# A two-block transformer kernel: the memory's values projected token by token

**Profile.** The page is one execution under the profiler, slowest core; times in us unless marked ns, Lnnn a source line. Parts: engine busy times, 40 slices in busy tenths (PEclk is TensorE's granted clock), DMA queues, the critical chain, the costliest instruction groups (busy, mean ns, idle before and its releaser), DMA issues.

```text
span 3432.3 us, 42280 instructions
## 1 busy us (share of the span) xinstructions
PE 3352.2 (98%) x15606; PEld 2750.1 (80%) x15606; DVE 1964.1 (57%) x2692; ACT 1334.2 (39%) x1893; POOL 214.5 (6%) x174
## 2 busy tenths in 40 slices
PE   8999999999999999999999999999999999999998
PEld 6877777888888888877778888888888777888887
DVE  5777766564446545678654544454446985454444
ACT  4455434332224342445544322332224565442223
POOL 1000000000000000036100000000000650000000
PEclk9999999999999999999999999999999999999999
DMA  4333332233333333222222333333332222123332
GB/s 142 99 86 87 95 93 92 86 114 98 99 98 88 97 98 98 85 81 87 74 86 62 94 92 96 92 104 98 98 92 87 86 87 74 65 83 96 93 94 85
DMA packets 426827, 314.26 MB, mean 92 GB/s; under 512 B 17512, under 2 KB 423456, under 8 KB 426672
## 3 DMA queue, kind: packets, MB, share of 16 engines
q1 hardware_dynamic: 423344, 302.29, 29.5%
q0 software_dynamic: 2896, 8.49, 0.8%
q10 hardware_dynamic: 432, 1.38, 0.1%
HBM read 309.99 MB, written 2.13 MB: 91 GB/s over the span
## 4 chain that ended last, share of the span: by engine, by line
PE 87%; DVE 8%; ACT 2%; issue 2%; DMA 0%; ACTq 0%; DVEq 0%; SPq 0%
PE G L725 76%; PE G L898 2%; DVE w_lo L1983 2%; PE G L879 1%; DVE arena L1832 1%; ACT w_hi L1256 1%; DVE small L1831 1%; PE B L714 1%; PE G L664 1%; PE B L643 1%; PE B L615 1%; PE G L917 1%; PE G L932 1%; PE B L575 0%; PE B L999 0%
## 5 line engine op out<-in xcount | busy, mean ns | idle before, releaser
L1256 ACT ACTIVATE w_hi<-raw 128x1024 fp32r<-128x1024 f32 x579 | 613.8, 1060 | 1472.7 <-PE G L725 1412.5
L1983 DVE TENSOR_TENSOR w_lo<-raw,w_hi 128x1024 fp32r<-128x1024 f32 x580 | 720.8, 1243 | 673.9 <-ACT w_hi L1256 671.1
L725 PE MATMUL G<-y_hi,w_hi 128*128 128x512 f32 x2320 | 915.2, 394 | 10.6 <-DVE w_lo L1983 9.8
L725 PE MATMUL G<-y_hi,w_lo 128*128 128x512 f32 x2320 | 903.5, 389 | 0.0
L725 PE MATMUL G<-y_lo,w_hi 128*128 128x512 f32 x2320 | 903.1, 389 | 0.0
L725 PE MATMUL G<-xn_hi,w_hi 128*128 128x512 f32 x1808 | 710.3, 393 | 9.5 <-DVE w_lo L1983 5.0
L725 PE MATMUL G<-xn_hi,w_lo 128*128 128x512 f32 x1808 | 703.9, 389 | 0.0
L725 PE MATMUL G<-xn_lo,w_hi 128*128 128x512 f32 x1808 | 703.6, 389 | 0.0
L725 PEld LDWEIGHTS G<-y_hi,w_hi 128*128 128x128 f32 x2320 | 435.6, 188 | 112.5 <-issue 16.2
L725 PEld LDWEIGHTS G<-y_lo,w_hi 128*128 128x128 f32 x2320 | 435.7, 188 | 93.1 <-issue 4.6
L725 PEld LDWEIGHTS G<-y_hi,w_lo 128*128 128x128 f32 x2320 | 435.5, 188 | 91.5
(11 more groups left out here) (435 smaller groups left out, 3103.7 us busy)
## 6 DMA issues: line engine op xcount, KB each, us to landing
raw<-in_w_in SPq DMA_DIRECT2D x128, 512.0 KB, 4.5
raw<-in_ffn_w_gate SPq DMA_DIRECT2D x88, 512.0 KB, 4.0
raw<-in_ffn_w_up SPq DMA_DIRECT2D x88, 512.0 KB, 5.2
raw<-in_ffn_w_down SPq DMA_DIRECT2D x64, 512.0 KB, 4.0
raw<-in_w_mlp_up SPq DMA_DIRECT2D x32, 512.0 KB, 4.6
raw<-in_w_mlp_down SPq DMA_DIRECT2D x32, 512.0 KB, 4.3
raw<-in_xa_wkv SPq DMA_DIRECT2D x32, 512.0 KB, 4.4
raw<-in_w_out SPq DMA_DIRECT2D x24, 512.0 KB, 4.0
```

The source lines that it names most:

```text
L725: m = pe.matmul(bank[:, 0:n], a[:, k, kt, :], b[:, kt * S:kt * S + n], start=(kt == tiles[0] and t == 0), stop=(kt == tiles[-1] and t == 2))
L1256: act.activation(w_hi[:, k], raw[:, 1 - q, :, k * P:(k + 1) * P], ACT.Copy).then_inc(s_whi, 1)
L1983: dve.tensor_tensor(w_lo[:, k], raw[:, 1 - q, :, k * P:(k + 1) * P], w_hi[:, k].bitcast(F32), ALU.subtract)\
```

**Starting point.**

| | us |
|---|---|
| median of 3 runs | 3432.53 (3431.17 to 3432.73) |
| the profiled execution, its own time | 3434.43 |
| its span in the trace | 3432.3 |
| PE busy | 3352.2 (98%) |
| DVE busy | 1964.1 (57%) |
| ACT busy | 1334.2 (39%) |
| mean granted TensorE clock | 0.996 of full |

**Computes.**

```python
def memory_cross_attention(h, mem_n, wq, wkv, wo):
    bsz, seq, _ = h.shape
    m = mem_n.shape[1]                                   # 256
    q = (h @ wq).reshape(bsz, seq, XA_HEADS, XA_DIM)     # 4 heads of 256
    k, v = jnp.split(mem_n @ wkv, 2, axis=-1)
    k = k.reshape(bsz, m, XA_HEADS, XA_DIM)
    v = v.reshape(bsz, m, XA_HEADS, XA_DIM)
    s = jnp.einsum('bshd,bmhd->bhsm', q, k).astype(jnp.float32) * (XA_DIM ** -0.5)
    p = jax.nn.softmax(s, axis=-1).astype(v.dtype)
    o = jnp.einsum('bhsm,bmhd->bshd', p, v).reshape(bsz, seq, D_MODEL)
    return o @ wo
```

**Change tried.** The value pairs (`BY_TOKEN`) are multiplied the other way round: the memory's normed tokens are the stationary operand (128 tokens by 128 of the contraction), the weights move (256 columns), and the result has the tokens on its partitions, as `xv` wants it. A pair's half k is now a half of the contraction, 4 tiles by all 256 columns, for the conversions too (`raw_part`, `weights_part`). The half panel x takes weight half k and token tile x % 2; `G[0]` and `G[1]` each collect over both values of k, so that `G[0]` is complete after the third half panel of a pair and `G[1]` after the fourth. ACT evacuates `G[0]` in the step of that third half panel, one later step than before, and straight into `xv`. The 16 turns, the four copies by DVE and PE's waits for them go; `xv` moves to the place of `xvt`.

```diff
@@ -82,6 +82,7 @@
     _at += _n
 TOTAL = _at
 COL["both_gains"] = 112
+BY_TOKEN = [P0[f"{_n}{_l}"] + _i for _n in ("xv",) for _l in range(2) for _i in range(NPAIR[f"{_n}{_l}"])]
 BANK = {}
 ROUND = 12582912.0
 PI = 3.1415925
@@ -323,8 +324,7 @@
 
         xq = arena[:, 6 * T:14 * T]
         xk = arena[:, 17 * T:21 * T]
-        xvt = arena[:, 22 * T:26 * T]
-        xv = at(33 * T, 2, D)
+        xv = at(22 * T, 2, D)
         xp = [at(26 * T + i * MEM, MEM) for i in range(2)]
         xpt = [at((27 + 2 * i) * T, 2, S) for i in range(2)]
 
@@ -406,6 +406,13 @@
         kv_pause = (19, 20)
         last_selection = {i: n for n, i in enumerate((-2, -1, 1, 2, 3, 4, 5, 7, 8, 9, 11, 12, 13, 15, 16, 18))}
 
+        def raw_part(n, k):
+            part = raw[:, n % 2, 4 * k:4 * k + 4, :] if n in BY_TOKEN else raw[:, n % 2, :, k * P:(k + 1) * P]
+            return part.rearrange("p a b -> p (a b)") if n in BY_TOKEN else part
+
+        def weights_part(w, n, k):
+            return w[:, k].rearrange("p a b -> p (a b)") if n in BY_TOKEN else w[:, k]
+
         def load_x(eng, t):
 
             eng.dma_start(x_in[:, t, :], A["x"][0, t * P:(t + 1) * P, :]).then_inc(s_x[t], 16)
@@ -655,7 +662,6 @@
                 if i >= 0:
 
                     x, b = cross_steps[i]
-                    pe.wait_ge(xa_v.sem, xa_v.at("xv", l, 6))
                     pe.wait_ge(xa_a.sem, xa_a.at("pt", l, i))
                     for d in range(2):
                         if b == 0:
@@ -868,10 +874,24 @@
                 if x % 2 == 0:
                     if k == 0 and i + P0[name] > P0[f"xk{l}"]:
                         pe.wait_ge(kv_a.sem, kv_a.at("out", l, x // 2 - 2))
-                    else:
+                    elif name[1] == "k":
                         pe.wait_ge(s_free, n)
                     pe.wait_ge(s_wlo, 2 * n + k + 1)
                 hi, lo = normed_for(name)
+                if name[1] == "v":
+                    m_ = x % 2
+                    if k == 0 and m_:
+                        pe.wait_ge(s_free, n)
+                    for kt in range(4 * k, 4 * k + 4):
+                        tokens = slice(kt * S + m_ * P, kt * S + (m_ + 1) * P)
+                        for t, (a, b) in enumerate(((hi, w_hi), (hi, w_lo), (lo, w_hi))):
+                            m = pe.matmul(G[m_][:, 0:256], a[:, tokens], weights_part(b, n, k)[:, kt % 4 * 256:kt % 4 * 256 + 256],
+                                          start=(kt == 0 and t == 0), stop=(kt == KT - 1 and t == 2))
+                    if m_:
+                        m.then_inc(s_mm, 1)
+                    elif k:
+                        m.then_inc(full.sem, full.mark("kv", l, i))
+                    return
                 for kt in range(4 * (x % 2), 4 * (x % 2) + 4):
                     if x < 2:
                         pe.wait_ge(norm_v.sem, norm_v.at("mem_lo", l, kt))
@@ -1047,10 +1067,6 @@
                     half_query(l, x)
                     if x == 1:
                         norm_pe(r + 2)
-                spare = 4 + 2 * (1 - P0[f"xo{l}"] % 2)
-                for j in range(0, 8, 2):
-                    turn(("xv", l, j), [xvt[:, (j + d) * MEM + t * P:(j + d) * MEM + (t + 1) * P]
-                                        for d in range(2) for t in range(2)], (xa_v, ("xv", l, j)), (spare, spare + 1, 0, 1))
                 cross_pe(pe, l, take, turn, half_query, part_of_output)
                 wide(False)
                 for i in range(1, 4):
@@ -1133,9 +1149,7 @@
                 name, i, k, n = kv_panel(l, p)
                 if p == 0:
                     act.wait_ge(full.sem, full.at("v_key", l, NB - 1))
-                if p == 8:
-                    act.wait_ge(conv_a.sem, conv_a.at("product", l, *products[-1]))
-                dst = cut(xk if name[1] == "k" else xvt, 2 * i + k, MEM)
+                dst = cut(xk, 2 * i + k, MEM) if name[1] == "k" else xv[:, k, i * 256:(i + 1) * 256]
                 ins = act.activation(dst, G[k][:, 0:MEM], ACT.Copy)
                 if k:
                     ins.then_inc(s_free, 1)
@@ -1162,10 +1176,22 @@
                     act.activation(att_pt(s)[:, 0:w], B[BANK.get(("p", l, s), 0)][:, 0:w], ACT.Copy)\
                        .then_inc(dsa_a.sem, dsa_a.mark("pt", l, s))
                 if p is not None:
-                    if k == 0:
-                        act.wait_ge(s_free, n)
-                    product(n, k)
-                    kv_out(p)
+                    if name[1] == "k":
+                        if k == 0:
+                            act.wait_ge(s_free, n)
+                        product(n, k)
+                        kv_out(p)
+                    elif k:
+                        product(n, k)
+                        kv_out(p)
+                x = i + 3 if i < kv_pause[0] else i + 1
+                if x >= 16 and x % 4 == 2 and i not in kv_pause and x < 32:
+                    name, j, _, n = kv_panel(l, x // 2)
+                    if j == 0:
+                        act.wait_ge(conv_a.sem, conv_a.at("product", l, *products[-1]))
+                    act.wait_ge(full.sem, full.at("kv", l, j))
+                    act.wait_ge(s_free, n)
+                    kv_out(x // 2 - 1)
                 if 0 <= i < len(products_left):
                     tap_product(act, l, *products_left[i])
                 if i == short_step:
@@ -1253,7 +1279,10 @@
                     return
                 act.wait_ge(s_load[1 - q], landed)
                 act.wait_ge(s_mm, 2 * n + (k + 1))
-                act.activation(w_hi[:, k], raw[:, 1 - q, :, k * P:(k + 1) * P], ACT.Copy).then_inc(s_whi, 1)
+                if isinstance(n, int):
+                    act.activation(weights_part(w_hi, n + 1, k), raw_part(n + 1, k), ACT.Copy).then_inc(s_whi, 1)
+                else:
+                    act.activation(w_hi[:, k], raw[:, 1 - q, :, k * P:(k + 1) * P], ACT.Copy).then_inc(s_whi, 1)
 
             def product(n, k):
                 act.wait_ge(s_mm, 2 * n + (k + 1))
@@ -1980,8 +2009,12 @@
                 if isinstance(n, int) and n + 1 > last_pair:
                     return
                 dve.wait_ge(s_whi, 2 * n + (k + 3))
-                dve.tensor_tensor(w_lo[:, k], raw[:, 1 - q, :, k * P:(k + 1) * P], w_hi[:, k].bitcast(F32), ALU.subtract)\
-                   .then_inc(s_wlo, 1)
+                if isinstance(n, int):
+                    dve.tensor_tensor(weights_part(w_lo, n + 1, k), raw_part(n + 1, k),
+                                      weights_part(w_hi, n + 1, k).bitcast(F32), ALU.subtract).then_inc(s_wlo, 1)
+                else:
+                    dve.tensor_tensor(w_lo[:, k], raw[:, 1 - q, :, k * P:(k + 1) * P], w_hi[:, k].bitcast(F32), ALU.subtract)\
+                       .then_inc(s_wlo, 1)
 
             def only_prep(name, extra=None):
                 def body(i, n, q, landed):
@@ -2650,11 +2683,6 @@
                 prep_lo(n, n % 2, 1)
                 for k in range(2):
                     query(l, 0, k)
-                for j in range(0, 8, 2):
-                    dve.wait_ge(full.sem, full.at("xv", l, j))
-                    dve.tensor_copy(xv[:, :, j * P:(j + 2) * P].rearrange("p t (d f) -> p d t f", d=2),
-                                    B[BANK.get(("xv", l, j), 0)][:, :].rearrange("p (d t f) -> p d t f", d=2, t=2))\
-                       .then_inc(xa_v.sem, xa_v.mark("xv", l, j))
                 cross_dve(dve, link, l, lo_of, prep_lo, query)
                 follow(f"xo{l}", 1.0, r + 3, "ffn2_norm_2", 8 * l)
                 ffn("f2", r + 3)
```

**Effect.** Run time stayed within half a per cent, up by 0.14%.

| | before | after |
|---|---|---|
| median, us | 3431.85 (3430.25 to 3434.51, 20 runs) | 3437.53 (3434.52 to 3439.82, 20 runs) |
| profiled execution, own time | 3434.43 | 3437.53 |
| its span | 3432.3 | 3435.7 |

The ratio is 1.0014, 95% interval 1.0008 to 1.002: 5.7 us slower, within the 0.2% that was called no change. On another occasion the same kernel measured 3436.82 against 3432.91, ratio 1.0011 (1.0002 to 1.002), 3.9 us. The forecast was +3.5 and 3436.0. These intervals are some 3 us wide to either side for eleven runs and 2 us for twenty; the scatter of the runs alone would put 5.7 between 4.2 and 6.7.

What follows compares the result with a forecast made beforehand. TensorE, busy 98% of the span, was taken as the bound, with its waits. Terms of 0 plus 0.5 (moved evacuation) and 3.0 (clock) gave +3.5 us on the 3432.53 median: 3436.0 us, range 3431.5 to 3439.5.

Steps and rivals of the forecast that it cites:

- Turns and copies: Start of cross attention: PE waits for DVE's query tile anyway, so removing 16 turns and four copies per layer saves 0.
- Half panels and conversions: Value pairs: swapped operands keep 1.44 us per half panel, contiguous reads keep about 1052 ns per conversion; 0 in all.
- The bounds of 31 us above and of 1 us either way: Limits on value-pair costs: up to 31 us if operand loads show beside matmuls; conversions between -1.0 and +0.9 us.
- Moved evacuation: ACT's evacuation moved into attention step 25 delays the copy PE waits for: 0.26 to 0.27 us per layer, +0.5 in all.
- the places that were called free: Attention steps 24 and 29, where ACT idles: moving an evacuation out of or into them gains or costs nothing.
- The clock: Cross-attention gap grows from 1.39 to 3.13 us, dropping TensorE to half clock, .8 per layer; 1.5 us each, +3.0 us.
- Waits that go: PE's wait for the last copy, ahead of each of 16 steps, is met long before; removing it saves 0.
- Sum: Whole kernel: four zeros plus 0.5 and 3.0 give +3.5 us, hence 3436.0 us.
- That the clock doesn't fall: Rival at the cross-attention gap: PE gets over it, or turns never held the clock up; 3433.0 us, chance .18.
- The long fall: Rival behind the cross-attention gap: half clock for 6.8 us in both layers, 3439.0 to 3439.8 us, chance .10.
- The turns' 3.5 us: Rival: PE's removed turn work, taken as 1.9 us per layer, comes out in both layers; 3429.2 us, chance .05.
- The slow operand swap: Rival in the value pairs: 384 matmuls with swapped operands cost 18 ns each, 6.9 us, up to 31; chance .05.

Runs made afterwards that it cites:

- the kernel without turns: Kernel before minus the 16 turns, the four copies and PE's wait for them per layer, values left unturned: 3437.12 us, 4.2 over before.
- the two kernels with both fillers: Kernel before with 12 unread turns in attention step 29: 3430.92 us; changed kernel with those plus 16 in the cross-attention gap: 3430.73 us.
- the late evacuation: Changed kernel with the third value pair's first-bank evacuation moved from step 25 to step 26 on ACT: 3432.53 us, 0.1 under before.
- the filler in step 29: Changed kernel with 12 unread identity turns on PE in attention step 29, ahead of its wait for ACT: 3432.82 us, 0.1 over before.

**Why the prediction was right.**

- **Turns and copies, saving 0.** Right, by the chain and by the kernel without turns: PE goes on when DVE's first query tile is done. Their worth shows only when that tile comes early, 0.8 us per layer.
- **Half panels and conversions, 0.** Right: 290 against 291 ns, 1052 and 1052, and the two kernels with both fillers differ by 0.2 us. The bounds of 31 us above and of 1 us either way weren't needed.
- **Moved evacuation, +0.5.** Right as a length of the chain: 6.42 for 6.15 us, at the place named. Nothing in the chain shows a cost at the places that were called free.
- **The clock, +3.0.** Right as a mechanism and nearly in size. The five traces with this gap (the changed kernel twice, the one without turns, and those with the late evacuation and with the filler in step 29) hold ten gaps of 3.13 us. Seven are followed by half clock, .7 where I had put .8; five for 3.4 us, two for 6.8. A fall of 3.4 us loses 1.6 us on these 512-wide matmuls (the next half panel starts 1780.79 - 1775.31 = 5.48 us later, at full clock 3.88), not the 1.5 that I had from the narrow half panels. A long one loses 2.9: in the kernel with the late evacuation PE's next pair of half panels begins at 2949.65 instead of 3.88 us behind 2942.91. That makes (5 x 1.6 + 2 x 2.9)/10 = 1.4 per gap, 2.8 in both layers. The filler measured 3.8 in the changed kernel and 2.1 where step 29 was filled too. The forecast of 3.0 took a fall as certain in both layers, though it gave each .8; with that factor it would have been 2.4.

```profile
2942.91 5.49 PE G L918 x12
...
2949.65 2.76 PE G L918 x12
```

- **Waits that go, 0.** Slightly wrong: -0.06 us in three steps of each layer, -0.36 in all, because the wait for the copies stood in front of a product that nothing covered there.
- **Sum.** +3.5 against parts of the chain that add up to +3.4, and +3.9 and +5.7 in the medians. The interval of the 5.7, +2.7 to +6.9, holds all of them, but the 2.2 us between 3.5 and 5.7 stand in no term, and their cause is open. That the spans of the two profiles differ by 3.4 as well is luck.
- **Rivals.** That the clock doesn't fall, with the Trainium skill's rule in TensorE: Matmul & The Clock Gate, Part 4: PE-mode transpose, is refuted for these fp32 turns. Behind the gap with 16 turns in it, which leave 1.39 us idle, no fall follows in eight places of four kernels, against seven in ten without turns; with 12 turns in step 29 none in six, against 16 in 16. The time at half clock went from 34.3 to 29.3 us and from 29.1 to 21.2. The long fall is real, two gaps of ten, but not the rule in both layers. The turns' 3.5 us didn't come out (16 turns are 16 records that start 0.109 us apart, so 1.74 us per layer and not the 1.9 that the prediction read from overlapping records). The slow operand swap isn't there.

What I had read too small is the kernel before: two waits of 2.56 us in the attention, named in the rows only as evidence for the clock, were themselves worth some 2 to 4 us.

**What to carry to other kernels.**

Work that lies in a wait costs nothing and may even earn something: before removing it, find what ends the wait, and ask how long PE then stands idle. Here the removal paid only after the chain that ends the wait was shortened, by putting one 0.7 us instruction of DVE ahead of one of 1.2 us that nobody needed as early. And where the clock reacts to waits, each single wait counts and not only their sum: 2.25 and 0.86 us in the place of one of 2.56 were the better arrangement here.

**What was unexpected in the hardware.**

- In the 14 profiles none of the 184 waits of PE from 1.2 to 1.6 us is followed within 2 us by a fall of the clock. From 1.8 us on some are: the wait of 2.56 us in 16 of 16 places, that of 3.13 us in 7 of 10, those of 2.25 and 2.27 us at PE's half panels in 2 of 8. So above 1.8 us the length alone doesn't decide; what else does, no run here shows.
- A wait of 2.3 us at the cross attention cost as much in the medians as one of 3.1 us (34.3 us at half clock in both kernels), while 1.4 us cost nothing (29.3 us, against 28.9 in the kernel before).
- Twelve turns of 128 x 128, 1.53 us of work that nobody reads, in a wait of 2.56 us, lowered the mean time at half clock by 8 us (give or take 4) over two layers. The median fell by 1.8 us only.
- The same wait is followed by half clock in one execution or layer and not in the other (3.13 us at 1775 and at 2948 us in the second profile of the changed kernel). The times of one kernel spread by some 5 us (3434.52 to 3439.82); how much of that is the clock isn't shown.
